# The second latent step opens with both tiles behind the last latent rows, not with its first tile inside them

## The chip, the cores and the metric

The kernel runs on one core of one Trainium2 chip. The metric is the device time of one launch in microseconds, as the median of several runs. Five engines work side by side, each through a queue of its own in program order: TensorE (PE in the profile; its weight loads are PEld), VectorE (DVE), ScalarE (ACT), GpSimd (POOL), which issues the gathers, and SyncE (SP), which issues the plain loads. They wait for each other by semaphores that are written out in the kernel.

## What is computed

Two trunk layers over 128 context tokens and 256 latent tokens. Everything is float32. Cut to what matters here:

```python
def trunk_layer(x, cond, lp, layer_idx, ctx_k, ctx_v, init_f, init_b, latent):
    sh1, sc1, g1, sh2, sc2, g2 = adaln(cond, lp["mod_w"], lp["mod_b"])
    mix, k, v, s_f, s_b = token_mixers(modulate(x, lp["norm1_w"], sh1, sc1), lp, ...)
    x = x + g1 * mix
    x = x + g2 * peer_ffn(modulate(x, lp["norm2_w"], sh2, sc2), lp)

def token_mixers(h, lp, ...):
    p_in, z, xbc, dt_raw, q, k, v = jnp.split(h @ lp["w_in"], offsets, axis=-1)
    ...                       # pooling, a convolution with a two-way scan, attention
    out = jnp.concatenate([pool_out, ssd_out, o], axis=-1) @ lp["w_out"]

def peer_ffn(h, lp):
    ...                       # 8 heads pick 16 of 16384 experts for each token
    act = jnp.einsum("td,thkd->thk", xb, u_tab[ib])
    return jnp.einsum("thk,thkd->td", jax.nn.gelu(act) * gb, v_tab[ib])
```

For each tile of 128 tokens, 128 expert rows of u and 128 of v are gathered, one index for each token and pick.

## The kernel before

The program runs four steps: step 0 is the context of layer 0 (one tile), step 1 the latents of layer 0 (two tiles), step 2 the context of layer 1, step 3 the latents of layer 1. A step has an opening (the norm of x, its transposes into hT, the projections q and k) and a dense part (v, dt, the convolution's channels xb, pz, the mixers, attention, the output projection, the choice of experts). In between the expert rows of the step before are worked off.

The rows are one stream, built in build_pass from the plans of gather_plans. Context rows come as u rows and v rows of 4 KB a token (0.5 MB each); latent rows as "f" rows that hold u and v side by side (1 MB each). An f row is a dot product on VectorE (L2071), a gelu on ScalarE for each two rows (L1511), a weighting on VectorE (L2043, L2051), and matmuls into two accumulators on TensorE (L1187). A u row is a dot product on VectorE (L2084). GpSimd issues the stream in order (L766). It waits for a slot, whose last user must be done, and for the row that lies some eight units behind to land (UNDER_WAY). Slots are a ring of 10 and stretches of other buffers that are lent for parts of the stream.

Every engine's queue is written by the same walk, run_beside (L2298): it goes through the pause names that opening and dense yield, and after each name calls gather for the rows that the plan has there. So a row's work stands between two pieces of dense work by hand-made tables: BESIDE_LATENT and BESIDE_OPENING for the latent steps, shares of weights for the context steps. What a context step leaves of the latent rows before it, the last BEHIND_CONTEXT = 10 duos (20 f rows), comes behind its dense part. It ends with "x", the update of x for tile 1 on VectorE (L2107 to L2112).

In these ten duos step 3's first tile already opens. tile_ahead squares, norms and transposes tile 0 and projects its q and k. Each projection is cut in half, with 2, 1, 2, 1 and 2 duos (BESIDE_AHEAD) at its five pauses. Two duos and x follow. Then opening(steps[3]) does tile 1 alone (behind = 1). On TensorE, the projections ahead are L898, all others L857. ScalarE evacuates transposes at L1282 and projections at L1251, and squares at L1270; VectorE norms at L1550 to L1597 (inverse_rms and one scaling). In the opening of step 3, rows u0 to u5 of step 2 (units of four rows) stand beside "h" and the two "in" pauses, u6 and u7 behind v, then the rotary part (L1793 to L1799), and u8 to u10 beside xb.

The weights of q, k, v, xb1, xb0 and pz share two slots, wring (load_chunk, L614): a chunk is loaded once the last matmul of the chunk before it in the slot is done, so v follows q, xb1 follows k, xb0 follows v. The plan of slots, the order of the loads and the rows are the same for one opening as for the other.

Of the kernel before, what the change touches and what calls it, by code (L numbers as in the profile page):

```python
# [62 lines left out]
VW_DUOS = 3  # L63
BESIDE_CHOOSING, BEHIND_CONTEXT = 25, 10
LENT_ROW, LEFT_ROWS = 8, 8
BESIDE_AHEAD = 2, 1, 2, 1, 2
UNDER_WAY = 8

# [7 lines left out]
STEPS = 2 * DEPTH  # L77
# [105 lines left out]
def build_pass(nc, io, where, known):  # L183
    jobs, events = known or ({}, {})
    stack = ExitStack()
    with stack:
# [53 lines left out]
        def region(at, n):  # L240
            return work[:, at:at + n]
# [165 lines left out]
        class Step:  # L407
            def __init__(self, k):
                self.k, self.layer, self.s = k, k // 2, 1 - k % 2
                self.first = k % 2 == 0  # L410
                self.lat = self.s == 0
                self.T = 2 - self.s
                self.X = 2 * self.s
                self.N = P * self.T
                self.NK = self.N + (P if self.lat else 0)

                self.early = k == 1
                self.ahead = k == 3
                self.halved = False
                self.scores_at = SCORES_BEHIND[self.lat] if k else SCORES_FIRST  # L420
                self.L = layouts[k]
# [5 lines left out]
        for st in steps:  # L427
            k, last = st.k, st.T - 1
# [50 lines left out]

        plans = gather_plans(steps)
        stream, after_step, ahead_from = [], {}, 0
        for k, plan in enumerate(plans):
            for name, events in plan.items():
                if name is None:
                    after_step[k] = len(stream)
                elif name == ("ahead", 0):
                    ahead_from = len(stream)
                for kind, ek, t, i in events:
                    if kind == "f":  # L490
                        stream.append((kind, ek, t, i))
                    elif kind in "uv":
                        stream += [(kind, ek, t, r) for r in range(i * UNIT, (i + 1) * UNIT)]
# [6 lines left out]
        def spare(views, first, last):  # L500
            extra.append((range(len(slots), len(slots) + len(views)), first, last))
            slots.extend(views)

        def spare_line(line, n, first, last):

            for i in range(0, n - 1, 2):
                wide[len(slots) + i] = line[:, i * D:(i + 2) * D]
            spare([line[:, i * D:(i + 1) * D] for i in range(n)], first, last)

        left_from = ahead_from + LEFT_ROWS  # L510
        spare_line(region(10288, 4 * D), 4, after_step[STEPS - 3], ahead_from - 1)
        spare_line(region(10288 + 4 * D, 4 * D), 4, after_step[STEPS - 3], row_no["u", STEPS - 2, 0, 0])
# [1011 lines left out]
        def _(dve):  # L1524
# [64 lines left out]
            def modulate(st, which, only=None):  # L1589
                name = ("h1", "h2")[which]  # L1590
                for t in range(st.T) if only is None else (only,):
                    dve.wait_ge(*after("ss", st.k, which, t))
                    col = t + norm_at(st, which)
                    inverse_rms(rstd[:, col:col + 1], ss[:, col:col + 1], D)
                    h = hn[st.X + t][:, :]
                    if which == 0:
                        V.tensor_scalar(h, x[st.X + t][:, :], rstd[:, col:col + 1], None, ALU.mult).then_inc(*mark(name, st.k, t))  # L1597
                        continue
                    dve.wait_ge(*taken("mod_a", st.k, 4, 1))
                    d(V.scalar_tensor_tensor(h, x[st.X + t][:, :], rstd[:, col:col + 1], mod_a[:, :], ALU.mult, ALU.mult))  # L1600
                    settle()
                    dve.wait_ge(*taken("mod_b", st.k, 3, 1))
                    V.tensor_tensor(h, h, mod_b[:, :], ALU.add).then_inc(*mark(name, st.k, t))
# [160 lines left out]
            def tile_ahead(st):  # L1764
                modulate(st, 0, 0)
                for i in range(len(BESIDE_AHEAD)):
                    yield ("ahead", i)
# [477 lines left out]
def spread(plan, names, events):  # L2245

    whole, so_far, done = sum(w for _, w in names), 0.0, 0
    for name, weight in names:
        so_far += weight
        upto = int(len(events) * so_far / whole + 1e-6)  # L2250
        plan.setdefault(name, [])
        plan[name] = plan[name] + events[done:upto]
        done = max(done, upto)

def gather_plans(steps):

    plans, left = [], []
    for k in range(len(steps) + 1):
        names = pauses_of(steps[k]) if k < len(steps) else []  # L2260
        labels = [name for name, _ in names]
        plan = {}

        def part(first, last):
            return names[labels.index(first):labels.index(last) + 1]

        if k and k < len(steps) and steps[k].T == 2:
            beside = beside_latent(steps[k - 1], steps[k].early)
            plan = {name: beside.get(name, []) for name in labels}
            left = events_two(steps[k])  # L2270
            plan["exp", 1] = plan["exp", 1] + left[:EARLY]
            left = left[EARLY:]
        elif k and k < len(steps):
            ends = [n + 1 for n, event in enumerate(left) if event[0] == "p"]
            dots, most = ends[-1 - BESIDE_CHOOSING - BEHIND_CONTEXT], ends[-1 - BEHIND_CONTEXT]
            spread(plan, part(names[0][0], ("wq", 3)), left[:dots])
            spread(plan, part(("ps", 0), ("exp", 0)), left[dots:most])
            for i, duos in enumerate(BESIDE_AHEAD):
                upto = ends[-1 - BEHIND_CONTEXT + sum(BESIDE_AHEAD[:i + 1])]
                plan["ahead", i] = left[most:upto]  # L2280
                most = upto
            plan[None] = left[most:]
            left = []
        elif k:
            plan[None] = left
        else:
            plan = {name: [("u", 0, 0, int(word[1:])) for word in text.split()] for name, text in BESIDE_CHOICE.items()}
            left = []
        plan.setdefault(None, [])
        plans.append(plan)  # L2290
    return plans
# [126 lines left out]
```

## Time and profile before

| | us |
|---|---|
| median of 3 runs | 2408.23 |
| lowest and highest of them | 2406.45, 2408.54 |
| the profiled execution | 2407.21 |
| its span in the profile | 2405.4 |
| busy in it: TensorE, VectorE | 1656.4, 1567.2 |
| busy in it: GpSimd, ScalarE | 977.5, 343.4 |

A row of the timeline of an engine is: start in us from the span's beginning, duration in us, engine, line, operation, output<-input, count, and in brackets the idle time just before it and what ended that. Rows of several instructions are merged, so their idle time inside is not seen.
### The profile page before, as it was taken

How to read it: one execution, taken by the hardware profiler on the slowest of the kernel's cores; microseconds unless marked ns; L12 is line 12 of the kernel's file. 1: busy time of each engine (PE TensorE's matmuls, PEld its weight loads, DVE VectorE, ACT ScalarE, POOL GpSimd, SP SyncE). 2: the span in 40 equal slices, each digit the busy share in tenths (PEclk: the TensorE clock that was granted, in tenths of full speed). 3: DMA queues.
4: the chain of work that ended last, by engine and by line, in shares of the span. 5: the costliest groups of instructions: out<-in, count | busy, mean ns of one | idle time of the engine just before them, and what ended most of it. 6: DMA issues, size and time to landing. Idle time of an engine off the chain costs nothing.

```text
span 2405.4 us, 21904 instructions
## 1 busy us (share of the span) xinstructions
PE 1656.4 (69%) x6740; PEld 666.9 (28%) x6740; DVE 1567.2 (65%) x4471; ACT 343.4 (14%) x973; POOL 977.5 (41%) x1028
## 2 busy tenths in 40 slices
PE   5899858896567667776656796888555556555654
PEld 2445533481123121223211263365111101110110
DVE  0339986778854665654687789587975555755555
ACT  1322143110010122200001124311000000000000
POOL 0004537556532333332333546755733333333332
PEclk8999878996688886787878897999677777787787
DMA  9989999999999999999999999998999999999997
GB/s 369 404 343 360 409 419 408 413 413 382 416 422 423 403 421 419 380 424 422 397 422 419 396 412 371 409 414 352 395 422 421 421 422 416 422 418 422 409 421 291
DMA packets 164327, 969.47 MB, mean 403 GB/s; under 512 B 18122, under 2 KB 20554, under 8 KB 88690
## 3 DMA queue, kind: packets, MB, share of 16 engines
q0 software_dynamic: 147456, 805.37, 82.2%
q1 hardware_dynamic: 16754, 162.70, 16.4%
q8 instruction: 54, 0.88, 0.2%
q14 instruction: 63, 0.52, 0.1%
HBM read 964.85 MB, written 3.15 MB: 402 GB/s over the span
## 4 chain that ended last, share of the span: by engine, by line
DMA 50%; PE 19%; DVE 19%; issue 8%; ACT 3%; POOL 1%; SPq 0%; POOLq 0%; DVEq 0%; ACTq 0%
DMA work<-peer_uv_in,vidx 21%; DMA ring<-peer_uv_in,vidx 18%; DMA wring<-peer_uv_in,vidx 4%; DVE ring L2084 4%; PE acc L1187 3%; PE psum L857 3%; PE psum L884 2%; DMA ring<-peer_uv_in,idx 2%; PE psum L1133 2%; DMA lent_line<-peer_uv_in,vidx 2%; PE acc L1209 2%; DVE work L1614 2%; DVE work L1609 1%; PE acc L783 1%; POOL ring L766 1%
## 5 line engine op out<-in xcount | busy, mean ns | idle before, releaser
L766 POOL DMA_INDIRECT ring<-peer_uv_in,vidx x366 | 350.4, 957 | 437.8 <-PE acc L1187 144.1
L1187 PE MATMUL acc<-work,cond 128*32 128x512 f32 x884 | 299.9, 801 | 174.6 <-DVE cond L2051 174.5
L1187 PE MATMUL acc<-ring,cond 128*32 128x512 f32 x784 | 254.6, 768 | 211.0 <-DVE cond L2051 211.0
L766 POOL DMA_INDIRECT work<-peer_uv_in,vidx x258 | 247.9, 961 | 365.0 <-PE acc L1187 132.8
L2071 DVE CUSTOM_DVE_ANT_0 work<-work,h_kept 128x1024 f32<-128x1024 f32 x221 | 268.8, 1219 | 188.3 <-DMA work<-peer_uv_in,vidx 178.2
L2071 DVE CUSTOM_DVE_ANT_0 ring<-ring,h_kept 128x1024 f32<-128x1024 f32 x196 | 236.8, 1218 | 147.8 <-DMA ring<-peer_uv_in,vidx 132.0
L766 POOL DMA_INDIRECT ring<-peer_uv_in,idx x193 | 182.4, 945 | 348.9 <-DVE idx L1731 204.0
L2084 DVE CUSTOM_DVE_ANT_0 ring<-ring,h_kept 128x1024 f32<-128x1024 f32 x193 | 225.3, 1216 | 15.6 <-DMA ring<-peer_uv_in,idx 14.3
L1511 ACT ACTIVATE dots<-dots 128x2 f32<-128x2 f32 x256 | 52.0, 203 | 1043.0 <-DVE dots L2071 1042.9
L1187 PEld LDWEIGHTS acc<-work,cond 128*32 128x32 f32 x884 | 54.8, 132 | 399.9 <-DVE cond L2051 252.5
L1133 PE MATMUL psum<-work,wring 128*128 128x256 f32 (+1 forms) x896 | 163.0, 344 | 3.0 <-ACT work L1251 3.0
L857 PE MATMUL psum<-wring,work 128*128 128x512 f32 (+1 forms) x400 | 153.3, 539 | 9.3 <-ACT work L1282 5.6
L1251 ACT ACTIVATE work<-psum 128x512 f32<-128x512 f32 (+3 forms) x224 | 93.5, 428 | 436.1 <-PE psum L1133 179.0
L1187 PEld LDWEIGHTS acc<-ring,cond 128*32 128x32 f32 x784 | 43.6, 127 | 392.7 <-DVE cond L2051 297.4
L1133 PEld LDWEIGHTS psum<-work,wring 128*128 128x128 f32 x896 | 144.3, 196 | 27.2 <-issue 9.1
L1209 PE MATMUL acc<-ring,lent_line 128*32 128x512 f32 x680 | 117.4, 737 | 49.0 <-DMA ring<-peer_uv_in,vidx 32.0
L1187 PE MATMUL acc<-wring,cond 128*32 128x512 f32 x224 | 80.6, 837 | 65.6 <-DVE cond L2051 65.6
L2071 DVE CUSTOM_DVE_ANT_0 wring<-wring,h_kept 128x1024 f32<-128x1024 f32 x56 | 68.1, 1220 | 55.7 <-DMA wring<-peer_uv_in,vidx 51.3
L857 PEld LDWEIGHTS psum<-wring,work 128*128 128x128 f32 x400 | 71.8, 197 | 91.7 <-issue 79.8
L1109 PE MATMUL psum<-wring,work 128*128 128x512 f32 x192 | 85.3, 604 | 2.3 <-ACT work L1437 2.3
L766 POOL DMA_INDIRECT wring<-peer_uv_in,vidx x56 | 52.4, 937 | 84.3 <-PE acc L1187 40.9
L1187 PE MATMUL acc<-lent_line,cond 128*32 128x512 f32 x156 | 54.2, 781 | 46.6 <-DVE cond L2051 46.6
(257 smaller groups left out, 2170.8 us busy)
## 6 DMA issues: line engine op xcount, KB each, us to landing
wring<-w_in_in SPq DMA_DIRECT2D x17, 2048.0 KB, 11.6
wring<-peer_wq_in SPq DMA_DIRECT2D x14, 2048.0 KB, 10.4
wring<-mod_w_in SPq DMA_DIRECT2D x10, 2048.0 KB, 10.3
ring<-mod_w_in SPq DMA_DIRECT2D x9, 2048.0 KB, 12.5
wring<-w_out_in SPq DMA_DIRECT2D x8, 2048.0 KB, 12.5
work<-mod_w_in SPq DMA_DIRECT2D x5, 2048.0 KB, 14.7
ring<-w_in_in SPq DMA_DIRECT2D x3, 2048.0 KB, 22.8
ring<-peer_uv_in,vidx POOLq DMA_INDIRECT x366, 11.7
```

What stands on the lines that cost most here:

```text
L766: nc.gpsimd.indirect_dma_start(row(kind, k, t, r)[0], None, io["peer_both" if kind == "f" else "peer_one"], bass.IndirectOffsetOnAxis(ap=a ...
L857: ins = mm(p[:, 0:n], st.L.hT[0][:, b, t * P:(t + 1) * P], w[:, b, slot:slot + n], start=(b == 0), stop=(b == DB - 1))
L884: ins = mm(p[:, 0:st.N], w[:, b, i * P:(i + 1) * P], st.L.hT[0][:, b, 0:st.N], start=(b == 0), stop=(b == DB - 1))
L1109: ins = mm(p[:, :], st.L.catT[:, b, t * P:(t + 1) * P], chunk("wo", k, cc)[:, b, :], start=(b == 0), stop=(b == DB - 1))
L1133: ins = mm(p[:, 0:N], chunk("wq", k, b // 4)[:, kb, (b % 4) * P:(b % 4 + 1) * P], st.L.hT[1][:, kb, 0:N], start=(kb == 0), stop=(kb == DB ...
L1187: ins = mm(acc[half][lane:lane + QUAD, :], vw_duo(k, t, i)[:, j * QUAD:(j + 1) * QUAD], held[:, D + half * CHUNK:D + (half + 1) * CHUNK], ...
L1209: ins = mm(acc[half][lane:lane + QUAD, :], w[:, at:at + QUAD], two[j - pair][0][:, half * CHUNK:(half + 1) * CHUNK], start=(r == 0), stop= ...
L1251: A(dst, src, ACT.Copy, scale=scale).then_inc(*take(*key))
L1511: A(dots[:, at:at + DUO], dots[:, at:at + DUO], ACT.Gelu_apprx_tanh).then_inc(*mark("gelu", k, t, i))
L1614: d(V.max_index(index[:, b * TOPK + 8 * r:b * TOPK + 8 * r + 8], top[:, b * TOPK + 8 * r:b * TOPK + 8 * r + 8], values[:, b * width:(b + 1 ...
L2071: V.tensor_tensor_reduce(held[:, 0:D], held[:, 0:D], h_kept[:, :], 1.0, 0.0, ALU.mult, ALU.add, dots[:, at:at + 1]).then_inc(u_used, 1)
L2084: V.tensor_tensor_reduce(held, held, h_kept[:, :], 1.0, 0.0, ALU.mult, ALU.add, dots[:, dots_at(k, t) + r:dots_at(k, t) + r + 1]).then_inc ...
```

## The change

The table BESIDE_AHEAD becomes empty and no step is marked as ahead. tile_ahead is not called any more. The ten duos and x of step 1 stand behind step 2's dense part without a break. opening(steps[3]) then runs with both tiles: two squares, two norms, 16 transposes, q for tiles 0 and 1, k for tiles 0 and 1. ahead_from, the place in the row stream from which the lent slots are counted, is now taken from after_step, which is the same row as before: GpSimd's 1026 instructions and SyncE's loads keep their order, and each row its slot. What they wait for is the same work, under other bank numbers of PSUM.

```diff
-BESIDE_AHEAD = 2, 1, 2, 1, 2
+BESIDE_AHEAD = ()
...
                 self.early = k == 1
-                self.ahead = k == 3
+                self.ahead = False
...
-        stream, after_step, ahead_from = [], {}, 0
+        stream, after_step = [], {}
...
-                elif name == ("ahead", 0):
-                    ahead_from = len(stream)
...
+        ahead_from = after_step[STEPS - 2]
         left_from = ahead_from + LEFT_ROWS
```

On TensorE, the queue around the last latent rows of step 1 was this (L1187 are the rows' matmuls, L845 the transposes, L898 the half projections of tile 0, L857 the projections q and k of tile 1 and v of both tiles):

```order
L1187 MATMUL acc<-work,cond 32x512 x6
L845 MATMUL psum<-const,hn 128x128 x8
L1187 MATMUL acc<-ring,cond 32x512 x2
L1187 MATMUL acc<-lent_line,cond 32x512 x2
L1187 MATMUL acc<-ring,cond 32x512 x4
L898 MATMUL psum<-wring,work 128x512 x4
...
L1187 MATMUL acc<-work,cond 32x512 x4
L845 MATMUL psum<-const,hn 128x128 x8
L857 MATMUL psum<-wring,work 128x512 x32
L857 MATMUL psum<-wring,work 128x8 x16
L884 MATMUL psum<-work,wring 128x256 x48
```

And in the changed kernel, where each line number is one lower, the same place reads:

```order
L1186 MATMUL acc<-work,cond 32x512 x8
L1186 MATMUL acc<-lent_line,cond 32x512 x2
L1186 MATMUL acc<-ring,cond 32x512 x8
L1186 MATMUL acc<-work,cond 32x512 x4
L844 MATMUL psum<-const,hn 128x128 x16
L856 MATMUL psum<-wring,work 128x512 x48
L856 MATMUL psum<-wring,work 128x8 x16
L883 MATMUL psum<-work,wring 128x256 x48
```

The 8 transposes and 16 matmuls of tile 0 have moved behind the last row's matmuls, in front of v, and stand there without a row between them.

On ScalarE, the queue from the end of step 1's rows was this (L1511 gelu, L1270 square, L1282 evacuation of transposes, L1251 of projections):

```order
L1511 ACTIVATE dots<-dots 128x2 [waits u_used] x4
L1270 ACTIVATE hn,small<-x 128x1024 [waits x_new]
L1282 ACTIVATE work<-psum,columns_of 128x128 [waits psum_full2,psum_taken1]
L1282 ACTIVATE work<-psum,columns_of 128x128 x3
L1282 ACTIVATE work<-psum,columns_of 128x128 [waits psum_full3]
L1282 ACTIVATE work<-psum,columns_of 128x128 x3
L1251 ACTIVATE work<-psum 128x512 [waits psum_full0,newv]
```

In the changed kernel it is this:

```order
L1510 ACTIVATE dots<-dots 128x2 [waits u_used] x11
L1269 ACTIVATE hn,small<-x 128x1024 [waits x_new] x2
L1281 ACTIVATE work<-psum,columns_of 128x128 [waits psum_full2,psum_taken1]
L1281 ACTIVATE work<-psum,columns_of 128x128 x3
L1281 ACTIVATE work<-psum,columns_of 128x128 [waits psum_full3]
L1281 ACTIVATE work<-psum,columns_of 128x128 x3
L1281 ACTIVATE work<-psum,columns_of 128x128 [waits psum_full0]
L1281 ACTIVATE work<-psum,columns_of 128x128 x3
L1281 ACTIVATE work<-psum,columns_of 128x128 [waits psum_full1]
L1281 ACTIVATE work<-psum,columns_of 128x128 x3
L1250 ACTIVATE work<-psum 128x512 [waits psum_full2,newv]
```

Both squares now stand behind the last gelu, and 16 evacuations in a row ahead of the first projection. On VectorE, the nine instructions of tile 0's norm have moved from between two rows to between the update of x and tile 1's norm.

## Rows read from the trace of the kernel before

**Rows 1.** The page, part 2: 40 equal slices of the span, GB/s.

```profile
GB/s 369 404 343 360 409 419 408 413 413 382 416 422 423 403 421 419 380 424 422 397 422 419 396 412 371 409 414 352 395 422 421 421 422 416 422 418 422 409 421 291
```

**Rows 2.** Windows: stretch, length, busy us by engine, PE clock, DMA share, GB/s.

```profile
1300.00:1310.00 10.00, 6.99 (x21) 2.09 (x22) 5.70 (x14) 2.91 (x10) 3.81 (x5) 0.83 1.00 403
1310.00:1320.00 10.00, 8.77 (x28) 2.57 (x26) 4.63 (x10) 0.89 (x3) 3.77 (x5) 1.00 1.02 427
...
1360.00:1370.00 10.00, 10.00 (x24) 4.49 (x23) 10.00 (x19) 0.60 (x1) 6.39 (x7) 0.98 0.97 338
...
1480.00:1490.00 10.00, 6.73 (x39) 3.36 (x32) 9.88 (x20) 0.62 (x2) 7.37 (x8) 0.84 0.74 228
```

**Rows 3.** The chain that ended last, in order of time: start, us, what.

```profile
1326.61 11.64 DMA work<-peer_uv_in,vidx
...
1339.89 5.31 PE acc L1187 x16
...
1348.71 1.16 ACT hn L1270 x2
...
1352.36 1.13 PE psum L845 x4
...
1353.57 2.91 ACT work L1282 x8
...
1356.52 9.03 PE psum L857 x16
...
1365.56 10.49 DMA wring<-w_in_in
...
1376.10 19.78 PE psum L857 x64
1395.88 23.57 PE psum L884 x96
```

**Rows 4.** Timeline of VectorE, end of step 1 and opening of step 3.

```profile
1317.82 0.16 DVE L2043 TENSOR_TENSOR wv<-dots,idx 128x2 f32<-128x2 f32 x1 [3.14 <-ACT dots L1511]
...
1349.89 0.15 DVE L1550 TENSOR_SCALAR root<-small 128x1 f32<-128x1 f32 x1 [1.22 <-ACT hn L1270]
...
1352.22 1.22 DVE L2079 COPY h_kept<-hn 128x1024 f32<-128x1024 f32 x1
...
1391.35 1.29 DVE L1793 TENSOR_TENSOR work<-work,const 128x512 f32<-128x512 f32 x2
...
1421.88 0.17 DVE L1839 TENSOR_SCALAR par<-par 128x16 f32<-128x16 f32 x1 [3.53 <-ACT par L1351]
```

**Rows 5.** Timeline of GpSimd: gathers, and what each waited for.

```profile
1305.21 0.94 POOL L766 DMA_INDIRECT ring<-peer_uv_in,vidx  x1 [5.02 <-PE acc L1187]
...
1319.17 0.94 POOL L766 DMA_INDIRECT ring<-peer_uv_in,vidx  x1 [1.56 <-DMA work<-peer_uv_in,vidx]
...
1436.71 0.93 POOL L766 DMA_INDIRECT hn<-peer_uv_in,idx  x1 [8.50 <-DVE dots L2084]
...
1480.40 0.94 POOL L766 DMA_INDIRECT ring<-peer_uv_in,idx  x1 [7.25 <-DVE dots L2084]
```

**Rows 6.** Timeline of ScalarE: last gelu, copies of k, v and v.

```profile
1342.07 0.20 ACT L1511 ACTIVATE dots<-dots 128x2 f32<-128x2 f32 x1 [4.81 <-DVE dots L2071]
...
1372.43 0.60 ACT L1251 ACTIVATE work<-psum 128x512 f32<-128x512 f32 x1 [6.21 <-PE psum L857]
1384.96 0.60 ACT L1251 ACTIVATE work<-psum 128x512 f32<-128x512 f32 x1 [11.93 <-PE psum L857]
1391.83 0.60 ACT L1251 ACTIVATE work<-psum 128x512 f32<-128x512 f32 x1 [6.27 <-PE psum L857]
```

**Rows 7.** Windows of TensorE alone: stretch, length, busy, clock, DMA share, GB/s.

```profile
1356.40:1365.60 9.20, 9.08 (x17) 0.79 0.95 327
...
1376.00:1385.00 9.00, 8.90 (x17) 0.81 1.02 418
```

**Rows 8.** The page, part 6: loads, KB each, median us to landing.

```profile
wring<-w_in_in SPq DMA_DIRECT2D x17, 2048.0 KB, 11.6
```

## The prediction

> **What bounds the kernel now.** I read the page first. The rate at which the DMA engines move bytes lies near 420 GB/s in most slices of the span [rows 1], so the gathers of expert rows are the first suspect. The windows of 10 us tell more: in the last latent rows of step 1 the DMA engines are busy throughout and move 403 and 427 GB/s (the 20 us from 1300), but soon after the opening of step 3 only 338 GB/s, and 228 GB/s at 1480 [rows 2]. The chain of waits, in order of time, says why [rows 3]. Up to 1338 it runs through gathered rows (11.64 us from issue to landing): the transfers bound the tail of step 1. From 1339.89 it leaves them and does not come back for the rest of the opening: the last weighted sums on TensorE (5.31 us), the update of x, then for tile 1 of step 3 the square on ScalarE (1.16 us), the norm on VectorE, the turning on TensorE (1.13 us to its first half), eight evacuations on ScalarE (2.91 us), q (9.03 us), the load of the v weights (10.49 us, issued when q's last matmul frees the slot), v with dt (19.78 us) and the convolution's projections (23.57 us, to 1419.45). This is a chain of computing, and what is added to it is late at its end. VectorE confirms it: at 1421.88 it has waited 3.53 us for ScalarE's exp of dt, which comes behind those projections [rows 4].
>
> **Part 1, the tail of step 1 without the ahead work.** TensorE loses 8 transposes and four half projections there, ScalarE a square, eight evacuations and two copies, VectorE one norm. The rows' pace is what counts. SP and the gather queue keep their order, and GpSimd starts a row of two halves each 2.5 us (0.94 us of work and 1.56 us of waiting for a row to land) [rows 5]. It once waited 5.02 us for a slot that TensorE freed, just behind the turning of tile 0 [rows 5], and the rate fell to 403 GB/s, with 427 in the next 10 us [rows 2]. Their mean is 415; against 421, the rate of most slices [rows 1], 20 us lose 0.3 us. VectorE's wait of 3.14 us for ScalarE [rows 4] is behind a landed row and ahead of the next, so it is absorbed. I take a gain of 0.3 us; the bounds are nothing and 1.0 us (20 us at 403 would lose 0.9).
>
> **Part 2, the norm and turning of tile 0 move behind x of tile 1.** Ahead of the update ScalarE is free: its last gelu is at 1342.07 [rows 6]. So it squares tile 0 before x of tile 1 is there, at no cost; the cover is the 6.4 us that it waits. VectorE can do tile 0's norm only behind that update, as its queue is in order. The norm lasts from 1349.89 to the copy of h_kept at 1352.22, 2.4 us with its rounding [rows 4]. It begins at 1348.7 in place of the 1.2 us wait for ScalarE, so tile 1's norm begins 1.2 us later than now. Then ScalarE: tile 0's evacuations begin at 1352.35 and take 2.91 us [rows 3], to 1355.25. Tile 1's first half is turned at 1354.7 (its norm ends at 1353.55, and 1.13 us of TensorE follow), so the second eight start 0.5 us later than they could, and end at 1358.15. Now they end at 1356.48. Cost: **1.7 us** on the path; from 1.2 (no queue on ScalarE) to 4.1 us (a whole norm and the second 1.7 us of waiting).
>
> **Part 3, q and k for tile 0.** Two more projections of eight full matmuls (16 halves in the trace) stand between the turning and v. What one costs is seen on ScalarE, which copies each out as it ends: k of tile 1 at 1372.43, where q ended at 1365.56, is 6.85 us; v of tile 1 is 1391.83 less 1384.96, 6.87 us [rows 3, 6]. The first, q, takes 9.03 us with a mean granted clock of 0.79 [rows 7]. I let the first of four be the slow one again. Cost: 2 x 6.87 = **13.7 us** on the path; 18.1 us if both run as the slow one.
>
> **Part 4, a wait that goes.** TensorE now ends k at 1372.4 and waits until 1376.10 for the v weights: 3.7 us [rows 3]. In the changed kernel q of tile 1 ends at 1358.2 + 9.0 + 6.9 = 1374.1; v's load goes out then and lands 10.5 us later at 1384.6, while k of both tiles runs to 1387.8. The wait of **3.7 us** is gone with 3.2 us to spare; the median landing of such loads, 11.6 us [rows 8], leaves 2.1. What is late next is the small load of xb1, issued at k's end (1387.8) and needed 13.7 us later: still in time by that median. With the wait goes its echo: v of tile 0 takes from 1376.10 to 1384.96, 8.9 us, at a mean granted clock of 0.81 [rows 7], 2.0 us more than v of tile 1. Gain together **5.7 us**; 3.7 if v is slow all the same, nothing if the load lands late.
>
> **Part 5, the rows of step 2 beside the opening.** VectorE starts its dot products 1.2 us later and then runs 32 of them as now, to 1391.35 and one [rows 4], where the rotary part waits for k of tile 1: copied out by 1388.5, so no wait. The next twelve dots follow, and VectorE stands at the dt part some 12 us ahead of ScalarE (3.5 us now). GpSimd gathers until its slots are full and waits for VectorE's dots, as now at 1436.71 (8.50 us) and 1480.40 (7.25 us) [rows 5]. Those waits grow by the shift, as the dots behind the convolution come later and no slot is added. Nothing of the shift is worked off by rows brought in sooner, since at 1480 the ring is full in both cases; all that follows is paced by slots that this chain frees, and then by rows. So the end is as late as the convolution.
>
> **The sum.** -0.3 + 1.7 + 13.7 - 3.7 - 2.0 = **+9.4 us**. The profiled execution took 2407.21 us (span 2405.4); it lies 1.0 us under the median of the runs, 2408.23. Against its own time the sum gives 2416.6, against the median 2417.6; I give **2417.0 us**, 0.4% slower.
>
> **The rivals.**
> *Absorbed: no change, 2408.* If the kernel were bound by its transfers here too, 9.4 us of TensorE would lie in the shadow of bytes that have to be moved in any case. For it: the DMA engines are 0.97 busy at 1360 and above 1.00 in the tail [rows 2]. Against it: the waits of 8.50 and 7.25 us are for slots, not for landings, and 228 GB/s at 1480 is a transfer engine short of work. The change must decide there: if GpSimd's waits for dots near 1436 and 1480 shrink rather than grow, this is it. I give it 0.13.
> The Trainium skill, "Perfetto Trace Analysis", section "What 'DMA-bound' means", calls a kernel DMA-bound when specific DMA engines are its bound, or when the issuing engine's sequencer is solid with DMA work. [...]
>
> *Partly absorbed: 2412 to 2414.* The rates of 338 GB/s (10 us from 1360) and 228 GB/s (10 us from 1480) hold 1.9 and 4.5 us of idle transfer against 415. If a fuller ring lets later rows arrive ahead where TensorE or VectorE wait for them now, up to half of the shift comes back: +4 to +6. Chance 0.11.
>
> *Worse: 2421 to 2424.* The v weights, landing beside gathers that no longer pause, come over 3.2 us late, or xb1's do. Then a wait like today's 3.7 us and its 2.0 us of slow clock return on top: 9.4 + 5.7 = 15.1 at most. For it: margins of 2 to 3 us. Against: the landing medians. Chance 0.10.
>
> *Faster: 2400.* One mechanism: the stream of rows, not the computing, sets the end, and the ahead work holds it back. Then the tail gains 1.0 us, and the dips at 1360 and 1480 fill (1.9 + 4.5 us) since slots come free from engines that are less interleaved: -7.4. It decides if the chain behind 1376 went through gathered rows; it does not [rows 3]. Chance 0.04. That the change moves nothing (tile 0's turning already done late) is ruled out by the order of the queues, apart from the square.
>
> **How the numbers follow.** The forecast has 0.62. Its bounds are -1.0 + 1.2 + 13.7 - 5.7 = 8.2 us and 0 + 4.1 + 13.7 - 3.7 = 14.1 us; both ends of each term at once are unlikely, and with the 2 us between the runs its own range is 2414 to 2420. To hold 8 in 10 the range takes in most of the partly absorbed case, and the low end of the worse one: 2411 to 2421. About 0.2%, 4.8 us, is what a measurement of this kernel can tell from no change. Slower by more: 0.62 + 0.10 + 0.09 of the partly absorbed = 0.81. Within: 0.13 + 0.02 = 0.15. Faster: 0.04.
>
> **What would show it.** In the profile of the changed kernel: four projections without a gap between the turning and v, the first near 9 us and the others 6.9; no wait of TensorE for w_in before v, and v of tile 0 in 6.9 us; the end of the convolution's projections 9 to 10 us later than 1419.45; VectorE waiting some 12 us or more for ScalarE's exp of dt (now 3.53); GpSimd's waits for dots near 1437 and 1480 later by the same. The tail of step 1 should end within 1 us of 1345.2. The forecast is wrong if TensorE's later start is made up before the expert gathers of step 3, if x of tile 1 comes many us earlier, or if a weight load lands late.

## The result and the profile after

| | before | changed |
|---|---|---|
| median of 9 runs (lowest to highest) | 2408.63 us (2402.40 to 2411.66) | 2417.11 us (2415.72 to 2427.07) |
| profiled execution, its span | 2407.21 us, 2405.4 us | 2419.31 us, 2417.5 us |

The changed kernel is 0.4% slower: ratio 1.0040, 95% interval 1.0029 to 1.0051, which is 7.0 to 12.3 us of 2408.63. The prediction was 2417.0 us (2411 to 2421).

The page of the changed kernel, part 2, the line that answers to [rows 1]:

```profile
GB/s 378 405 341 340 410 419 407 411 414 391 412 422 423 404 422 420 381 423 422 390 423 421 379 359 366 410 414 351 395 422 421 421 422 419 421 420 420 407 421 292
```

Slices 23 and 24, at about 1330 to 1450 us, differ behind the change: 379 and 359 where before had 396 and 412. That is the end of step 1's rows, the opening of step 3 and what follows it. (Slice 4 differs too, 340 against 360, but it lies at 180 to 240 us, in code that both kernels share.) The chain in order of time shows the same place (start, us, what), beside [rows 3]:

```profile
1328.48 11.68 DMA work<-peer_uv_in,vidx
...
1341.79 5.35 PE acc L1186 x16
...
1353.32 1.13 PE psum L844 x4
1354.53 5.69 ACT work L1281 x16
1360.27 48.64 PE psum L856 x128
1408.91 23.42 PE psum L883 x96
```

It is the same chain with longer links. ScalarE's evacuations are 16 in a row (5.69 us) where 8 were on the chain (2.91 us), and the projections q, k, v and dt run 48.64 us without a gap: the load of the v weights, 10.49 us of [rows 3], has left the chain. The copies on ScalarE give the price of each projection (timeline of the changed kernel; at the end of a row stands what ScalarE waited for):

```profile
1350.65 1.06 ACT L1269 ACTIVATE hn<-x 128x1024 f32<-128x1024 f32 x1 [5.49 <-DVE x L2111]
...
1370.44 0.60 ACT L1250 ACTIVATE work<-psum 128x512 f32<-128x512 f32 x1 [10.22 <-PE psum L856]
1377.25 0.60 ACT L1250 ACTIVATE work<-psum 128x512 f32<-128x512 f32 x1 [6.21 <-PE psum L856]
...
1397.85 0.60 ACT L1250 ACTIVATE work<-psum 128x512 f32<-128x512 f32 x1 [6.27 <-PE psum L856]
1404.71 0.60 ACT L1250 ACTIVATE work<-psum 128x512 f32<-128x512 f32 x1 [6.27 <-PE psum L856]
...
1432.35 0.56 ACT L1254 ACTIVATE work<-psum,par 128x256 f32<-128x256 f32 x1 [2.62 <-PE psum L883]
```

q of tile 0 takes from 1360.27 to 1370.44, 10.2 us. The five that follow it take 6.81 to 6.87 us each, v of tile 0 too (1397.85 less 1390.98).

VectorE and GpSimd now wait far longer for that chain (timelines of the changed kernel, VectorE's row first; they answer to the last rows of [rows 4] and [rows 5]):

```profile
1434.75 0.18 DVE L1838 TENSOR_SCALAR par<-par 128x16 f32<-128x16 f32 x1 [19.44 <-ACT par L1350]
```
```profile
1449.59 0.93 POOL L765 DMA_INDIRECT hn<-peer_uv_in,idx  x1 [22.34 <-DVE dots L2083]
...
1493.18 0.94 POOL L765 DMA_INDIRECT ring<-peer_uv_in,idx  x1 [7.24 <-DVE dots L2083]
```

The first of GpSimd's two waits grew from 8.50 to 22.34 us, and the second did not grow: it is the same wait, 12.8 us later. Windows of the changed kernel (columns as in [rows 2]), first the 10 us of the long wait and then three that follow:

```profile
1440.00:1450.00 10.00, 8.65 (x39) 5.07 (x37) 9.89 (x23) 1.88 (x2) 0.41 (x1) 1.00 0.30 103
1450.00:1460.00 10.00, 6.16 (x28) 3.30 (x28) 9.62 (x21) 4.23 (x10) 7.06 (x8) 0.66 1.01 430
...
1480.00:1490.00 10.00, 8.59 (x40) 6.67 (x39) 9.24 (x34) 5.94 (x21) 3.94 (x5) 0.72 1.03 413
1490.00:1500.00 10.00, 7.79 (x46) 3.63 (x47) 9.78 (x19) 0.06 (x1) 5.19 (x6) 0.83 0.59 201
```

And the same windows of the program in the kernel before, 13 us earlier on its clock:

```profile
1427.00:1437.00 10.00, 8.77 (x39) 5.18 (x37) 9.89 (x24) 1.88 (x2) 1.23 (x2) 1.00 1.03 411
1437.00:1447.00 10.00, 6.24 (x28) 3.33 (x28) 9.62 (x21) 4.03 (x10) 7.19 (x8) 0.66 1.02 430
...
1467.00:1477.00 10.00, 8.83 (x40) 6.87 (x40) 9.28 (x33) 5.90 (x22) 4.14 (x5) 0.70 1.03 409
1477.00:1487.00 10.00, 7.57 (x44) 3.42 (x44) 9.75 (x20) 0.30 (x2) 5.02 (x5) 0.83 0.67 227
```

With the ring full, the transfer engines stand largely idle in one window (103 GB/s where 411 flowed). From the next window on the two kernels look alike, engine by engine. That is where the added computing became time.

To compare ten kernels I cut each profiled span at three points: ScalarE's square of x of tile 1 (1348.71 before), the last scaled copy of the convolution's projections on ScalarE (1419.48 before) and SP's issue of the store to y_prompt_out (1754.39 before). The stretches are the **tail point** (when the square starts), the **opening**, the **middle** and the **rest**, in us:

| kernel | tail point | opening | middle | rest |
|---|---|---|---|---|
| before | 1348.7 | 70.8 | 334.9 | 651.0 |
| changed | 1350.7 | 81.7 | 334.8 | 650.4 |

Of the 12.1 us between the spans the opening holds 10.9, the tail point 1.9, and the stretches behind give back 0.7.

### The profile page after: what moved, and what is told of

Its sections match the earlier page's. It is cut to its first block, busy times and chain, and to the rows that moved or that the text cites. A ratio compares the mean times of both kernels' runs of the same rounds, so it can differ in the third digit from the quotient of the medians.

```text
span 2417.5 us, 21900 instructions
## 1 busy us (share of the span) xinstructions
PE 1663.2 (69%) x6740; PEld 672.6 (28%) x6740; DVE 1567.3 (65%) x4471; ACT 343.5 (14%) x973; POOL 979.5 (41%) x1028
## 3 DMA queue, kind: packets, MB, share of 16 engines
q0 software_dynamic: 147456, 805.37, 81.8%
## 4 chain that ended last, share of the span: by engine, by line
DMA 49%; PE 20%; DVE 17%; issue 9%; ACT 3%; POOL 2%; SPq 0%; POOLq 0%; DVEq 0%; ACTq 0%
DMA work<-peer_uv_in,vidx 22%; DMA ring<-peer_uv_in,vidx 17%; DMA wring<-peer_uv_in,vidx 5%; PE psum L856 4%; PE acc L1186 4%; DVE ring L2083 4%; PE psum L883 2%; DMA ring<-peer_uv_in,idx 2%; PE acc L1208 2%; DMA lent_line<-peer_uv_in,vidx 1%; POOL ring L765 1%; PE psum L810 1%; PE psum L1132 1%; PE acc L782 1%; DVE work L1613 1%
## 5 line engine op out<-in xcount | busy, mean ns | idle before, releaser
L1186 PE MATMUL acc<-ring,cond 128*32 128x512 f32 x784 | 261.0, 786 | 215.1 <-DVE cond L2050 215.0
L856 PE MATMUL psum<-wring,work 128*128 128x512 f32 (+1 forms) x432 | 169.2, 549 | 6.2 <-ACT work L1281 6.2
L856 PEld LDWEIGHTS psum<-wring,work 128*128 128x128 f32 x432 | 79.6, 201 | 96.6 <-issue 88.7
```

The costliest lines, as they stand in the source:

```text
L856: ins = mm(p[:, 0:n], st.L.hT[0][:, b, t * P:(t + 1) * P], w[:, b, slot:slot + n], start=(b == 0), stop=(b == DB - 1))
L1186: ins = mm(acc[half][lane:lane + QUAD, :], vw_duo(k, t, i)[:, j * QUAD:(j + 1) * QUAD], held[:, D + half * CHUNK:D + (half + 1) * CHUNK], ...
```

## The experiments

Each kernel was timed in five rounds beside the kernel before (medians of before: 2407.82 us for the first four kernels, 2407.08 us for the other four). The eight and the changed kernel in one table:

| kernel | tail point | opening | middle | rest | median, us | ratio to before (95%) |
|---|---|---|---|---|---|---|
| k_late | 1348.1 | 70.5 | 334.1 | 651.5 | 2407.02 | 1.0003 (0.9994 to 1.0013) |
| q_late | 1348.7 | 78.4 | 335.1 | 652.1 | 2415.39 | 1.0031 (1.0019 to 1.0042) |
| qk_late | 1349.3 | 77.0 | 334.9 | 650.7 | 2413.24 | 1.0024 (1.0015 to 1.0033) |
| thin_qk0 | 1349.6 | 73.1 | 333.5 | 650.4 | 2411.46 | 1.0011 (1.0000 to 1.0022) |
| dots4 | 1352.1 | 81.8 | 329.7 | 651.2 | 2414.98 | 1.0025 (1.0015 to 1.0036) |
| dots12 | 1348.8 | 81.5 | 336.6 | 651.3 | 2419.39 | 1.0050 (1.0037 to 1.0063) |
| k_half | 1346.3 | 68.7 | 335.8 | 651.3 | 2407.60 | 1.0000 (0.9990 to 1.0009) |
| klate_dots4 | 1351.0 | 70.4 | 335.7 | 650.5 | 2406.15 | 1.0001 (0.9992 to 1.0011) |
| changed | 1350.7 | 81.7 | 334.8 | 650.4 | 2417.11 | 1.0040 (1.0029 to 1.0051) |

The theory: TensorE's chain sets the end of the opening, so each projection that comes back into it costs its 6.87 us, less what the wait for the v weights hides once. The rival: the stream of rows sets the pace, and the projections lie in its shadow.

### Which projection comes back: k_late, q_late, qk_late

Three kernels made from the one before, which keep the norm and the turning of tile 0 ahead, and move only k's projection (k_late, AHEAD = 'q', shown), only q's (q_late, 'k'), or both (qk_late, an empty text) back into the opening. ScalarE's copies follow the same condition:

```diff
+AHEAD = 'q'
...
                 for i, name in enumerate("qk"):
-                    pe.wait_ge(*chunk_landed(name, st.k))
-                    p = job(pe, name, st.k, 0)
...
+                    if name in AHEAD:
+                        pe.wait_ge(*chunk_landed(name, st.k))
+                        p = job(pe, name, st.k, 0)
...
-                    project(st, "q", CHUNK, only=behind)
+                    project(st, "q", CHUNK, only=behind if "q" in AHEAD else None)
...
-                    project(st, "k", CHUNK, only=behind)
+                    project(st, "k", CHUNK, only=behind if "k" in AHEAD else None)
```

> Kernel before, but of tile 0's opening only the norm, the transposes and q run ahead; k of tile 0 stands in the opening of step 3, between q and k of tile 1. Measured locally from the end of the x update of tile 1 to the end of the convolution's projections on TensorE: 70.8 us before, 81.7 us changed. My theory (a chain on TensorE with v's load hung on the end of q): k of tile 0 costs 6.9 us and takes away the wait for the v weights (3.7 us) and the slow clock behind it (2.0 us): 72.0 us, and +1.2 us in all against the kernel before, TensorE without a gap before v. Rival (each projection simply costs its length, the wait stays): 77.7 us and +6.9.

> Kernel before, but of tile 0's opening the norm, the transposes and k run ahead, and q of tile 0 stands in the opening of step 3 ahead of q of tile 1. The same matmuls as in k_late stand in the opening, but v's load now goes out one projection later. My theory: the wait of some 3.7 us for v and the slow clock behind it stay, so the stretch is 70.8 + 6.9 = 77.7 us and the time +6.9 us against before, 5.7 more than k_late. Rival (what counts is how much work is moved, not what hangs on it): the same time as k_late.

> Kernel before, but only the norm and the transposes of tile 0 run ahead; q and k of both tiles stand in the opening. My theory: both projections, 13.7 us, less the wait and its slow clock, 5.7 us: stretch 78.8 us, +8.0 us against before; the rest of the changed kernel's cost (1.7 us) is the norm and turning of tile 0. If the first projection is as slow as in the changed kernel (10.2 us where 9.0 were taken), 1.1 more. Rival (norm and turning behind x are the larger part, as VectorE's and ScalarE's queues are held up): stretch near 72 to 75 us.

**k_late** costs nothing that can be measured: ratio 1.0003 (0.9994 to 1.0013), opening 70.5 us against 70.8, where the theory had 72.0. TensorE's timeline:

```profile
1355.87 40.22 PE L858 MATMUL psum<-wring,work 128*128 128x512 f32 x112 [2.20 <-ACT work L1286]
1395.95 7.15 PE L885 MATMUL psum<-work,wring 128*128 128x256 f32 x32
1404.39 14.08 PE L885 MATMUL psum<-work,wring 128*128 128x256 f32 x64 [1.29 <-DMA wring<-w_in_in]
```

The first row holds five projections and the two of dt, without a wait; before it was four, dt's and the wait. k of tile 0 (6.87 us) stands where TensorE waited 3.7 us, and v of tile 0 no longer runs slow (2.0 us); that leaves 1.2 us to pay. Two things at the convolution's start were in nobody's forecast, and gain 1.8 us on balance (from the copy of v of tile 1 to the last scaled copy 25.85 us, 27.65 before): dt's second projection and the first block are 3.3 us faster, and a wait of 1.29 us for weights appears behind the second block. Without them k of tile 0 would have cost its 1.2 us and a first projection slower by 0.3 us.

**q_late** costs 3.1 parts in a thousand with the same number of matmuls. TensorE's timeline:

```profile
1356.56 23.15 PE L858 MATMUL psum<-wring,work 128*128 128x512 f32 x48 [2.21 <-ACT work L1286]
1383.67 19.68 PE L858 MATMUL psum<-wring,work 128*128 128x512 f32 x64 [3.96 <-DMA wring<-w_in_in]
```

The load of the v weights goes out when q's last matmul frees the slot. With q of tile 0 ahead of that matmul the load starts 6.87 us later, and the wait behind k stays (3.96 us; 3.7 before). With k of tile 0 in the opening the load starts as early as ever and is covered. So the two projections that the change moves are not worth the same: of k's 6.87 us the chain pays 1.2, and q's are paid whole. The opening of 78.4 us against 70.8 is 7.6 us: q's 6.87, and the rest in a slower first projection (9.5 against 9.0 us) and a longer wait (3.96 against 3.7).

**qk_late** has both in the opening, as the changed kernel has, and differs from it in the norm and turning alone: 77.0 us against 81.7, where the theory had 78.8. Its projections too run without a gap (TensorE's timeline):

```profile
1357.07 46.72 PE L858 MATMUL psum<-wring,work 128*128 128x512 f32 x128 [2.19 <-ACT work L1286]
```

From the square to q's start it takes 7.8 us (1349.26 to 1357.07), the changed kernel 9.6 (1350.65 to 1360.27): the norm and turning of tile 0 cost 1.8 us. Another 1.2 us is q of tile 0 (9.0 against 10.2 us), and 1.7 us are again the convolution's start, with a wait of 1.38 us for its weights (from the copy of v of tile 1 to the last scaled copy 25.94 us, 27.64 in the changed kernel). The sum is 4.7 us, the whole difference between the two openings.

### Tile 0's projections nearly emptied: thin_qk0

The changed kernel, where q and k of tile 0 in step 3 sum one block of eight; so 14 of 16 matmuls are left out, and the values of tile 0 in step 3 are others.

```diff
-                    for b in range(DB):
+                    blocks = 1 if k == 3 and t == 0 and name in "qk" else DB
+                    for b in range(blocks):
```

> Changed kernel, but q and k of tile 0 in step 3 sum one block of eight (seven of eight matmuls of each left out), all else in its place: the price of the matmuls by itself, with the tail of step 1 as in the changed kernel. My theory (the cost is TensorE's time in the opening, the tail gives nothing): two matmuls of about 1 us and 1.7 us for norm and turning remain, v's load waits as before: stretch 73 to 75 us, +2.5 to +4 us against before. Rival (the cost lies in the tail or in the row stream, not in the matmuls): the time stays within 2 us of the changed kernel, +8 to +9.

The opening falls from 81.7 to 73.1 us, and the ratio to 1.0011 (1.0000 to 1.0022). TensorE's timeline shows the old wait back:

```profile
1359.20 18.36 PE L857 MATMUL psum<-wring,work 128*128 128x512 f32 x36 [2.68 <-ACT work L1282]
1381.06 19.17 PE L857 MATMUL psum<-wring,work 128*128 128x512 f32 x64 [3.50 <-DMA wring<-w_in_in]
```

By ScalarE's copies q of tile 0 ends 8.0 us sooner (2.2 us in place of 10.2), k of tile 0 6.0 us sooner (0.9 in place of 6.9), and q of tile 1, now the slow one, 1.7 us later (8.5). The wait takes back 3.5 us and the slow v behind it 2.0, and the convolution's start gains 1.7 as above: -8.0 - 6.0 + 1.7 + 3.5 + 2.0 - 1.7 = -8.5 us, of 8.6 measured. This is the loss measured from its other end. The tail, the rows' order and the norm and turning behind x are those of the changed kernel, and still most of the loss is gone: most of it is the two projections'.

### VectorE's spare time put to use: dots4 and dots12

In the changed kernel VectorE waits 19.44 us ahead of the exponential of dt, and has row products to do behind it. Two kernels move them forward, through the table that lays side work beside step 3:

```diff
 dots4:
-BESIDE_OPENING = {..., ("in", 3): "u8 u9", ("in", 4): "u10"}
+BESIDE_OPENING = {..., ("in", 3): "u8 u9", ("in", 4): "u10 u11"}
-    ... BESIDE_LATENT | BESIDE_OPENING | {"dt": "u11"}
+    ... BESIDE_LATENT | BESIDE_OPENING | {"dt": "", "conv": "u12 u13"}
 dots12: ("in", 4): "u10 u11 u12 u13", and {"dt": "", "conv": ""}
```

> The changed kernel with one unit of VectorE's side work put elsewhere: the four row products that stand between step 2's last taps and its copy of the running sums (the trace of the changed kernel has them at 1448.10 to 1452.66) are done before the exponential of dt, in the time where VectorE waits 19.44 us; the two units that stood behind that copy stay there. Theory (TensorE's late opening sets the end of the opening, VectorE waits for it with time in hand): the end of the causal convolution stays (81.7 us behind x), the copy comes 4 x 1.14 = 4.6 us earlier, the time falls by 4.4 us against the changed kernel, to about 2412.7, +4.2 against before (ratio 1.0017). Rival 1 (the stream of rows sets the pace of this stretch): the products wait for rows that land late, the 19.44 us shrink by more than 4.6 and the time does not fall (2417). Rival 2 (what waits behind the copy is TensorE's own work or a transfer): the copy is earlier and the time falls by less than 1.

> As the run before, and the two units behind the copy of the running sums (eight products, 9.1 us) go into VectorE's wait of 19.44 us as well: it does 12 x 1.14 = 13.7 us of products more ahead of the exponential of dt, which leaves 19.44 - 13.7 = 5.8 us of the wait, if the rows are there. Theory: the eight lie beside TensorE's and ScalarE's own chain behind the copy, so they give at most another 1 us: 2411.5 to 2412.7. Rival (all of VectorE's side work is on the path, so that its lost 13 to 19 us are what the change costs): the time falls by up to 13.7, to about 2403.5 to 2405, faster than before. If the rows are not there in time, a wait of a product for a row of its ring appears and the time stays nearer 2417.

**dots4**: ratio 1.0025 (1.0015 to 1.0036), where the theory had 1.0017 and the changed kernel has 1.0040 (1.0029 to 1.0051). The opening is unchanged (81.8 us), and the middle falls by 5.1 us, from 334.8 to 329.7. VectorE's timeline, dots4:

```profile
1436.25 0.17 DVE L1838 TENSOR_SCALAR par<-par 128x16 f32<-128x16 f32 x1 [13.06 <-ACT par L1350]
...
1439.70 9.97 DVE L1867 SCALAR_TENSOR_TENSOR work<-work,par 128x256 f32<-128x256 f32 x24
1449.59 0.18 DVE L1881 COPY small<-psum 128x32 f32<-128x32 f32 x1
```

From the exponential to the copy of the running sums it is now 13.3 us; in the changed kernel it is 17.9 (1434.75 to 1452.66). That is the 4.6 us of the theory: the four products there are on the path, and VectorE's wait has room for them. The length shows it, and the time less clearly, as the two intervals overlap and 2414.98 us is 2.3 more than the theory's 2412.7. Four products done sooner also free four slots sooner; that this is not the gain, dots12 shows.

**dots12** does not follow the theory: 2419.39 us, ratio 1.0050 (1.0037 to 1.0063), where 2411.5 to 2412.7 was expected, and 2403.5 to 2405 by the rival. What happened is what the expectation named as a third case. VectorE's timeline, dots12 (at the end of a row, what it waited for):

```profile
1414.90 1.22 DVE L2083 CUSTOM_DVE_ANT_0 hn<-hn,h_kept 128x1024 f32<-128x1024 f32 x1 [2.07 <-DMA hn<-peer_uv_in,idx]
...
1423.74 1.22 DVE L2083 CUSTOM_DVE_ANT_0 ring<-ring,h_kept 128x1024 f32<-128x1024 f32 x1 [2.50 <-DMA ring<-peer_uv_in,idx]
...
1427.60 1.22 DVE L2083 CUSTOM_DVE_ANT_0 ring<-ring,h_kept 128x1024 f32<-128x1024 f32 x1 [2.63 <-DMA ring<-peer_uv_in,idx]
...
1438.19 0.18 DVE L1838 TENSOR_SCALAR par<-par 128x16 f32<-128x16 f32 x1 [0.28 <-ACT par L1350]
```

And ScalarE's, dots12:

```profile
1437.94 0.21 ACT L1350 ACTIVATE par<-par 128x16 f32<-128x16 f32 x1 [5.55 <-DVE par L1836]
```

VectorE waits eight times for rows, 9.5 us in all (2.07, 2.50, 2.63 and five of 0.3 to 0.7 us), and comes to the exponential late: ScalarE, which had its table loaded, waits 5.55 us for VectorE. So 13.7 us of products fit into the 19.44 us by VectorE's count, and do not fit by the rows'. The spare time is VectorE's alone, since the transfers were running at 408 and 400 GB/s in these stretches (20 us from 1420). Here the stream of rows does set the pace, and it lies close behind TensorE's chain: somewhere between four and twelve products brought forward, the rows take over. Against the changed kernel itself dots12 is neither faster nor slower beyond the noise (1.0037 to 1.0063 and 1.0029 to 1.0051 overlap).

dots12 also shows what filling the idle window is worth. With twelve slots free sooner GpSimd issues twelve more gathers than in the changed kernel before it waits long for VectorE, and the wait is this (its timeline, dots12):

```profile
1467.94 0.94 POOL L765 DMA_INDIRECT ring<-peer_uv_in,idx  x1 [22.21 <-DVE dots L2083]
```

In the 10 us from 1440 the transfers move 416 GB/s, 103 in the changed kernel. Yet from VectorE's copy of the running sums to the store to y_prompt_out it takes 315.1 us, against 314.5 in the changed kernel and 313.9 in dots4. Rows brought in sooner gain nothing there, and neither do the eight products taken from behind that copy, as the theory had it.

### k_half and klate_dots4: is there a faster kernel between the two?

k_half is the kernel before, with the second four matmuls of k of tile 0 in the opening, ahead of k of tile 1:

```diff
 TensorE, ahead part, between k's fourth and fifth matmul:
+                            if name == "k":
+                                k_half.append(p)
+                                break
 TensorE, opening:
+                    if st.ahead:
+                        for b in range(DB // 2, DB):
+                            ins = mm(k_half[0][:, :], st.L.hT[0][:, b, 0:P], chunk("k", k)[:, b, :], start=False, stop=(b == DB - 1))
+                        ins.then_inc(*made("k", k, 0))
                     project(st, "k", CHUNK, only=behind)
```

> The kernel before with one edit: of k's product for tile 0 the second four of eight matmuls (3.4 us) are moved from step 1's last rows to the opening, just ahead of k of tile 1; q stays ahead whole. Theory (the opening runs at TensorE's pace once v's weights are there, and v's 3.7 us wait gives way to any work put ahead of it): the wait of 3.7 us before v goes, 3.4 us of work come, and the slow clock behind the wait (2.0) goes: x's end to the end of the convolution 70.8 + 3.4 + 0.3 - 3.7 - 2.0 = 68.8 us, the time 2406 to 2408 (ratio 0.999 to 1.000). Rival (the transfers set the opening's pace: the load for the convolution's first blocks starts with v's last matmul, as the two kernels with k or q in the opening showed): a wait of 1 to 4 us appears ahead of the convolution, and the time is 2408 to 2410. The price of 6.9 us a product predicts against both: if four matmuls cost all of their 3.4, 2411.

```profile
1363.23 3.60 PE L930 MATMUL psum<-wring,work 128*128 128x512 f32 x8
1367.60 7.10 PE L857 MATMUL psum<-wring,work 128*128 128x512 f32 x16 [0.78 <-ACT work L1261]
1375.02 17.47 PE L857 MATMUL psum<-wring,work 128*128 128x512 f32 x64 [0.31 <-DMA wring<-w_in_in]
```

In TensorE's timeline the wait ahead of v is down to 0.31 us, and the opening is 68.7 us where 68.8 was expected: 3.6 us of matmuls more and 2.1 us less of time. That the two agree so well is luck. k of tile 1 took 7.9 us by ScalarE's copies, 1.1 more than before, with a wait of 0.78 us for ScalarE, and the convolution's start gained 1.7 us that nobody had forecast. And the ratio is 1.0000 (0.9990 to 1.0009), while the middle is 0.9 us longer. VectorE waits 2.64, 1.46 and twice 0.3 us for rows just ahead of the exponential, and ScalarE waits 0.28 us for VectorE there, so 0.3 of the 0.9 us are the rows'; what the rest is was not traced. Opening and middle together are 1.1 us shorter than before (404.6 against 405.7), which is too little for these runs to tell from nothing.

klate_dots4 is k_late with the table of dots4:

> The kernel before with k's product for tile 0 in the opening (q's ahead, as measured: no difference from before) and, besides, the four row products between the last taps and the copy of the running sums done ahead of the exponential of dt. There VectorE waited only 2.60 us in the former, and waited for rows twice before (4.28 and 1.34 us). Theory (VectorE's spare time there is what TensorE's late opening gives): 2.60 of the 4.6 us are hidden, 2.0 delay the exponential's side, and the copy comes 2.6 us earlier: 2404.4 (ratio 0.998 to 0.999), which would be faster than both kernels. Rival (rows land too late for four more products): the wait for rows grows instead and the exponential comes 4 to 5 us later; the time is 2407 to 2410.

VectorE's first wait for a row, and ScalarE's for VectorE (their timelines, klate_dots4):

```profile
1414.56 1.22 DVE L2089 CUSTOM_DVE_ANT_0 ring<-ring,h_kept 128x1024 f32<-128x1024 f32 x1 [3.54 <-DMA ring<-peer_uv_in,idx]
```
```profile
1428.98 0.22 ACT L1356 ACTIVATE par<-par 128x16 f32<-128x16 f32 x1 [5.44 <-DVE par L1842]
```

Its ratio is 1.0001 (0.9992 to 1.0011), which is k_late's. Here the rival holds: VectorE waits seven times for rows between 1414 and 1426 (7.5 us together), ScalarE waits 5.44 us for VectorE, and the middle is 1.6 us longer than in k_late (335.7 against 334.1). No version beats the kernel before by more than can be measured.

## Why the prediction was right, and where its steps were off

The sum of 9.4 us was right in sign and nearly in size: 7.0 to 12.3 us by the ratio, and 10.9 us in the opening of the profiled executions, where 9.7 were forecast (9.4 without the tail's -0.3). Measured, the opening's terms are 1.8 + 13.7 + 1.1 - 3.7 - 2.0 = 10.9 us; the 1.1 is the one that was missing. The convolution's projections end at 1432.33, 12.9 us later than 1419.45 where 9 to 10 were named: the 10.9, and 1.9 us that both kernels' shared part took longer in this execution. That the median of 2417.11 lies 0.1 us from the forecast 2417.0 is luck: the missing 1.1 us and the tail's 0.3 stand against 0.7 us less behind the opening and the scatter of the runs. The upper bound of the sum, 14.1 us, leaves out Part 3's own upper bound (18.1) and Part 4's lower one (nothing); with both it would be 0 + 4.1 + 18.1 - 0 = 22.2 us. Part by part:

- **Part 1, the tail, -0.3 us.** This gain did not come. The weighted sums of x end at 1347.14 (1341.79 and 5.35), 1.9 us later than the 1345.2 that I named, where I allowed 1 us. The delay is not the change's: ScalarE's gelu of 1262.55 before stands at 1264.35, 1.8 us late, in code that both kernels share (ScalarE's timelines, before and then changed):

```profile
1262.55 0.20 ACT L1511 ACTIVATE dots<-dots 128x2 f32<-128x2 f32 x1 [2.41 <-DVE dots L2071]
```
```profile
1264.35 0.20 ACT L1510 ACTIVATE dots<-dots 128x2 f32<-128x2 f32 x1 [2.41 <-DVE dots L2070]
```

  dots4 and dots12 have the changed kernel's code up to this point, and their tail points are 1352.1 and 1348.8: such a point differs by 3 us between executions. From that gelu to the tail point it is 86.2 us before, and 86.3, 86.3 and 86.2 in the changed kernel, dots4 and dots12: without the ahead work the tail is no shorter. The rate rose in the window that I had counted on (403 to 420 GB/s), and that bought nothing.
- **Part 2, norm and turning, +1.7 us.** Measured 1.8, in the changed kernel against before and against qk_late (9.6 against 7.8 us both times).
- **Part 3, two projections, +13.7 us.** The two came in at 6.81 to 6.87 us each. The step that failed is beside them, "I let the first of four be the slow one again": the first was to run in 9.0 us and took 10.2, so this term was under-sized by 1.1 us. The granted clock of that stretch was lower (TensorE alone, columns as in [rows 7]):

```profile
1360.20:1370.60 10.40, 10.33 (x17) 0.71 0.90 317
```

  It is 0.71 against 0.79 [rows 7]. The kernels that turn tile 0 ahead have 9.0 to 9.5 us, whether projections go ahead with it or not (qk_late has none ahead: 9.0), and the changed kernel, dots4 and dots12 have 10.0 to 10.3. So the 1.1 us come with the moved norm and turning of Part 2, not with the projections; by what way the clock is lower there was not tried.
- **Part 4, the wait and its slow clock, -5.7 us.** As forecast: no wait for weights ahead of v, and v of tile 0 in 6.87 us. q_late and thin_qk0 show that it was the load of the v weights, hung on q's last matmul. The wait that I named as next, for xb1, came in no kernel. The wait of 1.3 to 1.4 us in k_late, qk_late, thin_qk0 and klate_dots4 is for xb0, behind the two blocks that xb1 holds; that load goes out at v's last matmul, and the prediction did not price it.
- **Part 5, nothing worked off.** It held: the middle is 334.8 against 334.9 us. Two sizes in it were wrong. VectorE's idle time is 19.44 us, not "some 12": the waits of 1.48 and 3.21 us for rows that the kernel before has at 1412 and 1416 are gone besides the shift. And only the first of GpSimd's two waits grew (by 13.8 us); the second is preceded by the same work in both kernels and is merely later, which the prediction did not keep apart.
- **The rivals.** Absorbed and partly absorbed fall with the windows: the 10 us from 1440 carry 103 GB/s, transfer engines without work, and are not made up. The Trainium skill, "Perfetto Trace Analysis", section "What 'DMA-bound' means", calls a kernel DMA-bound when specific DMA engines or the issuing engine's sequencer bind it. This case's trace does not show that for the opening: its end moved by 10.9 us with the computing, and GpSimd, which issues the gathers, then waited 22.34 us for VectorE. The busy share of the transfer engines, 0.97 at 1360 [rows 2], did not tell it. Worse: the weights came in time. Faster: the tail gave nothing.

The cause is shown: projections put back one by one (k_late, q_late, qk_late) and emptied (thin_qk0) move the end of the opening by what the forecast's rows say, once the convolution's start (1.7 to 1.8 us) is set apart, and the stretches behind keep their length unless VectorE's side work is moved.

## What to carry to other kernels

Work that moves onto a chain is not priced by its duration alone: look at what hangs on the last instruction of the stage it joins. Here 5.7 of k's 6.87 us are covered, since they fill a wait of 3.7 us for a load that goes out earlier and spare the slow clock behind it (2.0 us), and q's 6.87 us are paid whole, since that load goes out behind them. And idle time on an engine beside the chain (19.44 us on VectorE) holds only as much work as its inputs arrive for: in the changed kernel four products fitted and twelve did not (dots4, dots12), and where the opening ends sooner four did not fit either (klate_dots4). When a change slows such a chain, first count how long the stretches behind it are; equal lengths (334.9 and 334.8 us) say that nothing is worked off, without any look at rates.

## What was not expected of the hardware

**The clock at the convolution's start.** Behind the two small projections of dt (128x8) TensorE's granted clock falls in some kernels and not in others. TensorE alone, the 7 us from the convolution's first matmul, first the changed kernel, then k_late, then qk_late:

```profile
1408.80:1415.80 7.00, 7.00 (x22) 0.63 1.00 414
```
```profile
1395.90:1402.90 7.00, 7.00 (x34) 1.00 1.01 421
```
```profile
1403.70:1410.70 7.00, 7.00 (x33) 1.00 1.02 421
```

TensorE is busy throughout in all three, but 22 matmuls run in the first stretch and 34 and 33 in the others. ScalarE waits 5.9 to 6.3 us for the first block in the changed kernel, before, q_late, dots4 and dots12, and 3.46 us in k_late, qk_late, thin_qk0 and klate_dots4. In these profiles, one for each kernel, it goes with the program and not with the execution: the changed kernel, dots4 and dots12, the same on TensorE up to here, have 0.63, 0.61 and 0.65, k_late and klate_dots4 have 1.00 both, before has 0.60 and k_half 0.76. The step down is worth 2.7 us, of which 1.3 to 1.4 us is given back at once, as the faster block then waits for its weights. What ahead of it decides is open: a wait of TensorE ahead of v does not (the changed kernel has none and falls, thin_qk0 has one and does not fall), and no run was made to settle it.

**Executions of one program differ locally by as much as the effect of a small edit.** The tail points of the ten profiles lie between 1346.3 and 1352.1 us, and three of one code up to there (changed, dots4, dots12) 3.3 us apart; single marks of a profile are to be compared only as lengths from a nearby mark.
